# A decoder layer on eight cores: W_rs behind the conv units, h and r_conv split into high and low parts, nine ring buffers

### Which function is being tuned?

```
h   = RMSNorm_pre(x)
[u_ssm | g_ssm | xc | Bc | Cc | g_conv | r_ssm | r_conv] = h @ W_in
A:  S5 scan over u_ssm, y = Re(C s) + D u -> GELU -> GLU, times SiLU(g_ssm), @ W_ssm_out
B:  Bc * causal_dwconv3(Cc * xc), times SiLU(g_conv), @ W_conv_out
merge = sigmoid(r_ssm) * yA + sigmoid(r_conv) * yB ; o = merge @ W_o
x   = x + RMSNorm_post(o)
x   = x + RMSNorm_ple((p @ W_ple) * sigmoid(x @ W_ple_gate))
```

### Which lines change?

rc is split into high and low parts like the output projections, and so is this core's h (`hx_hi`, `hx_lo`). ScalarE puts rc's copies between the copies of the earlier blocks' states, VectorE its subtractions ahead of each half of the tree. W_rs goes from before the bc units to behind the last cc unit, in the list of loads and on TensorE; the four `outputs` move to behind bc 6, xc 0, cc 1 and xc 3. The tail's ring has nine buffers instead of seven. The reciprocal root in the norms of o and of the last product has other constants and one dependent step less, and the order of splits around them differs. The warm-up has 18 matmuls instead of 22, the wait ahead of the gate 4 instead of 3.

```diff
-    for name in ("rc", "rs"):
-        units += natural(name, 0, D) + natural(name, 1, D)
+    units += natural("rc", 0, D) + natural("rc", 1, D)
     units += channels("bc", KD)
     for pair in range(KD // 2):
         units += [(name, 2 * pair + i) for name in ("xc", "cc") for i in range(2)]
+    units += natural("rs", 0, D) + natural("rs", 1, D)
...
-    RAW, RING, TAIL_RING = 14, 4, 7
+    RAW, RING, TAIL_RING = 14, 4, 9
...
-    WARM_UP, IN_WAIT = 22, 3
+    WARM_UP, IN_WAIT = 18, 4
...
+                    elif u[0] == "rc":
+                        n = gate_units.index(u)
+                        if n >= EARLY:
+                            wait_used(act, gate_units[n - EARLY])
+                        elif n >= 4:
+                            wait_side(act, ("v", G // 4 - 1))
+                        else:
+                            wait_used(act, ("x", NPRIOR))
+                            wait_side(act, ("e_t", G // 4 - 1))
...
+            S.activation(hx_hi[:], hx[:, :, HALO:TX], ACT.Copy).then_inc(hx_hi_done, 1)
             for b in range(8):
                 powers_out(b)
             for b in range(8):
                 v_out(b)
+                if b % 2:
+                    hi_upto((gate_units[b // 2], None))
             silu_gc(1)
+            hi_upto((gate_units[EARLY - 1], None))
...
+            hi_upto((gate_units[-1], None))
             sigmoid_gate("rc", 0)
             sigmoid_gate("rc", 1)
             gelu(0)
-            sigmoid_gate("rs", 0)
...
-                yield ts(c, a, -0.5 * RMS_SCALE * RMS_SCALE, ALU.mult)
-                yield stt(b, o, a, o, ALU.mult, ALU.mult)
-                yield stt(b, b, -10.0 / 3.0, b, ALU.add, ALU.mult)
-                yield stt(o, b, 5.0, o, ALU.add, ALU.mult)
-                yield stt(b, o, c, o, ALU.mult, ALU.mult)
-                yield stt(o, b, 1.5, o, ALU.add, ALU.mult)
+                yield stt(a, o, a, o, ALU.mult, ALU.mult)
+                stt(b, a, -4.244913303814371, a, ALU.add, ALU.mult)
+                yield stt(c, a, -0.9041567578535628, a, ALU.add, ALU.mult)
+                yield stt(o, b, 5.27246465847167, o, ALU.add, ALU.mult)
+                yield stt(o, c, 1.7088872095281746, o, ALU.add, ALU.mult)
...
+            V.tensor_tensor(hx_lo[:], hx[:, :, HALO:TX], hx_hi[:].bitcast(f32), ALU.subtract).then_inc(hx_split, 1)
             c_blocks()
+            lo_tail(*gate_units[3])
             for half in range(2):
+                if half == 1:
+                    lo_tail(*gate_units[7])
                 pairs = slice(PAIRS // 2 * half, PAIRS // 2 * (half + 1))
...
             states(1)
             y_in(0)
+            gate_product(0)
+            gate_product(1)
             states(2)
...
-            native_rows("rc", {})
-            native_rows("rs", {(0, 2): first_outputs, (1, 2): lambda: outputs(1)})
-            channel_units("bc", 0, KD, {4: lambda: outputs(2)})
+            pe.wait_ge(hx_split, 1)
+            for half in range(2):
+                o = opened(("rc", half))
+                for kk in range(KD // 2):
+                    natural_unit(("rc", half, kk), o, hx_hi, hx_lo, KD)
+            channel_units("bc", 0, KD, {6: first_outputs})
+            between = {("xc", 0): 1, ("cc", 1): 2, ("xc", 3): 3}
             for pair in range(KD // 2):
                 for name in ("xc", "cc"):
                     for i in range(2):
                         channel_unit((name, 2 * pair + i), own_and_halo, KD, TX)
-                    if (name, pair) == ("xc", 0):
-                        outputs(3)
+                    if (name, pair) in between:
+                        outputs(between[name, pair])
+            native_rows("rs")
             pe.wait_ge(y1_ready, KS)
```

More of the change, by code:

```diff
@@ L58 @@
 TAIL = ("co", "so", "wo", "ple", "gate")
-SPLIT = ("x", "xs", "wu") + TAIL
+SPLIT = ("x", "xs", "wu", "rc") + TAIL
 NATURAL = ("rc", "rs") + TAIL
@@ L85, in build_block @@
     AX = mybir.AxisListType
-    RAW, RING, TAIL_RING = 14, 4, 7
+    RAW, RING, TAIL_RING = 14, 4, 9
     NORM_PARTS = [(0, 2), (2, NPRIOR + 1)]
     SQ_RING = 6
-    RMS_SCALE = 0.375
-    WARM_UP, IN_WAIT = 22, 3
+    RMS_SCALE = 0.273285
+    WARM_UP, IN_WAIT = 18, 4
     weight_index = {u: w for w, u in enumerate(WEIGHT_UNITS)}
@@ L97, in build_block @@
     BANKS += [(("gc", 1), (2,)), (("gs", 0), (3,)), (("bu", 0), (4, 5, 6, 7)), (("rc", 0), (0,)), (("rc", 1), (1,))]
-    BANKS += [(("rs", 0), (2,)), (("y", 0), (3,)), (("bu", 1), (4, 5, 6, 7)), (("rs", 1), (0,)), (("bc", 0), (1,))]
-    BANKS += [(("bc", 1), (2,)), (("xc", 0), (0,)), (("cc", 0), (4,)), (("xc", 1), (5,)), (("cc", 1), (6,))]
-    BANKS += [(("xc", 2), (7,)), (("cc", 2), (0,)), (("xc", 3), (1,)), (("cc", 3), (2,)), (("glu", 0), (3,))]
+    BANKS += [(("bc", 0), (2,)), (("bc", 1), (0,)), (("y", 0), (3,)), (("bu", 1), (4, 5, 6, 7)), (("xc", 0), (1,))]
+    BANKS += [(("cc", 0), (2,)), (("xc", 1), (1,)), (("cc", 1), (0,)), (("xc", 2), (1,)), (("cc", 2), (4,))]
+    BANKS += [(("xc", 3), (5,)), (("cc", 3), (6,)), (("rs", 0), (7,)), (("rs", 1), (0,)), (("glu", 0), (3,))]
     BANKS += [(("co", 0), (4,)), (("so", 0), (5,)), (("co", 1), (6,)), (("m_t", 0), (3,)), (("so", 1), (7,))]
@@ L122, in build_block @@
     PIECES += [(u, None) for u in UNITS if u[0] == "x"]
-    PIECES += [(u, None) for u in UNITS if u[0] in TAIL]
+    gate_units = [u for u in UNITS if u[0] == "rc"]
     tail_units = [u for u in UNITS if u[0] in TAIL]
+    PIECES += [(u, None) for u in gate_units + tail_units]
     piece_count = {piece: n + 1 for n, piece in enumerate(PIECES)}
@@ L138, in build_block @@
         raw = [at(f"raw{i}", 4 * i, [P, 1024]) for i in range(RAW)]
-        RING_KB = [56, 64, 72, 80, 164, 88, 96]
-        ring_hi = [at(f"ring_hi{i}", RING_KB[i], [P, 1024], f32r) for i in range(TAIL_RING)]
-        ring_lo = [at(f"ring_lo{i}", RING_KB[i] + 4, [P, 1024], f32r) for i in range(TAIL_RING)]
+        HI_KB = [56, 64, 72, 80, 164, 88, 96, 160, 108]
+        LO_KB = [60, 68, 76, 84, 168, 92, 100, 104, 112]
+        ring_hi = [at(f"ring_hi{i}", HI_KB[i], [P, 1024], f32r) for i in range(TAIL_RING)]
+        ring_lo = [at(f"ring_lo{i}", LO_KB[i], [P, 1024], f32r) for i in range(TAIL_RING)]
+        hx_hi = at("hx_hi", 80, [P, KD, NT], f32r)
+        hx_lo = at("hx_lo", 84, [P, KD, NT], f32r)
+        EARLY = 7
+        EARLY_KB = [164, 176, 184, 132]
+        early_hi = ring_hi[0:3] + [at(f"early_hi{i}", EARLY_KB[i], [P, 1024], f32r) for i in range(4)]
+        early_lo = ring_lo[0:3] + [at(f"early_lo{i}", EARLY_KB[i] + 4, [P, 1024], f32r) for i in range(4)]
         wu_hi = at("wu_hi", 88, [P, KD, SSM_W], f32r)
@@ L149, in build_block @@
         s_i = [at(f"s_i{i}", 102 + 4 * i, [P, 4, NT]) for i in range(2)]
-        og = at("og", 104, [P, D])
-        sig_e = at("sig_e", 108, [P, D])
+        og = at("og", 180.5, [P, D])
         sg = at("sg", 114, [P, KD, NT])
@@ L193, in build_block @@
         b_c = at("b_c", 160, [P, 2, KS, P])
-        xt_hi = at("xt_hi", 180.5, [P, KD, NT], f32r)
+        xt_hi = at("xt_hi", 196.5, [P, KD, NT], f32r)
         xt_lo = at("xt_lo", 172, [P, KD, NT], f32r)
@@ L210, in build_block @@
         e_val = at("e_val", 176, [P, D])
+        sig_e = e_val
         e_gain = at("e_gain", 184.5, [P, D])
@@ L290, in build_block @@
         sig_ready = sem("sig_ready")
+        hx_hi_done = sem("hx_hi_done")
+        hx_split = sem("hx_split")
         y_read = sem("y_read")
@@ L331, in hi_lo @@
                 return flat(wu_hi[:, cols, :]), flat(wu_lo[:, cols, :])
+            if u[0] == "rc":
+                n = gate_units.index(u) % EARLY
+                return early_hi[n][:], early_lo[n][:]
             return ring_hi[ring_slot(u)][:], ring_lo[ring_slot(u)][:]
@@ L407, in _ @@
                     sp.dma_start(b_c[:], b_blk).then_inc(b_loaded, 16)
-                if u == ("glu", 0):
+                if u == ("co", 1, 0):
                     sp.wait_ge(state_ready, KS)
                     sp.dma_start(post_row[:], post_norm.partition_broadcast(P)).then_inc(rows_loaded, 16)
-                if u == ("co", 0, 2):
+                if u == ("co", 1, 2):
                     sp.dma_start(ple_row[:], ple_norm.partition_broadcast(P)).then_inc(rows_loaded, 16)
-                if u == ("co", 1, 0):
+                if u == ("so", 1, 0):
                     sp.dma_start(x_own[:], x_nat).then_inc(rows_loaded, 16)
@@ L482, in hi_upto @@
                         else:
-                            wait_used(act, ("x", NPRIOR))
+                            wait_used(act, gate_units[-1])
                             if n >= RING:
@@ L589, in _ @@
             S.activation(flat(u_f[:]), ps(("u_t", 0)), ACT.Copy).then_inc(u_f_ready, 1)
+            act.wait_ge(hx_ready, 1)
+            wait_used(act, ("x", NPRIOR))
+            S.activation(hx_hi[:], hx[:, :, HALO:TX], ACT.Copy).then_inc(hx_hi_done, 1)
             for b in range(8):
@@ L611, in _ @@
             xc_copy(0)
+            xc_copy(1)
```

(70 more changed lines are left out.)

### Where does the old version spend its time?

How to read it: one execution, slowest core, us unless ns; L and a number is a source line. 1 busy time by engine, 2 the same in 40 slices (tenths; PEclk the granted TensorE clock), 3 DMA queues, 4 the chain that set the end, 5 groups by cost and what they waited for, 6 DMA issues and landing times.

```text
span 220.4 us, 3799 instructions; the slowest of 8 cores (219.0 to 220.4 us)
## 1 busy us (share of the span) xinstructions
PE 209.2 (95%) x1428; PEld 175.8 (80%) x1428; DVE 186.1 (84%) x464; ACT 90.4 (41%) x153; POOL 1.8 (1%) x8
## 2 busy tenths in 40 slices
PE   8999998999999999999999999999999999979970
PEld 8988886888999997444549998999998888766860
DVE  0668999999995999999999999617579999989955
ACT  2557487800838413001010100224369764867440
POOL 1000000100000000000000000000000000000000
PEclk9999999999999999999999999999999999996997
DMA  5999999999999489899989999999999999960002
GB/s 131 327 294 313 323 331 339 340 326 335 328 300 274 157 221 260 274 259 311 295 241 260 266 278 280 258 280 399 303 326 344 333 333 331 320 242 12 3 0 95
DMA packets 16866, 58.63 MB, mean 266 GB/s; under 512 B 1872, under 2 KB 2256, under 8 KB 16848
## 3 DMA queue, kind: packets, MB, share of 16 engines
q1 hardware_dynamic: 16704, 58.13, 84.4%
q10 hardware_dynamic: 144, 0.26, 0.4%
HBM read 57.86 MB, written 0.52 MB: 265 GB/s over the span
## 4 chain that ended last, share of the span: by engine, by line
PE 46%; DVE 38%; DMA 7%; issue 3%; ACT 2%; SPq 2%; DVEq 0%; ACTq 0%
PE banks L1305 18%; PE banks L1277 8%; PE banks L1278 8%; PE banks L1279 8%; DMA raw<-in_w_units 7%; DVE rot L1041 5%; DVE rot L705 5%; DVE tree L705 4%; DVE ring_lo L705 2%; SPq L433 2%; PE banks L1376 2%; PE banks L1392 1%; DVE s_i L1061 1%; DVE rot L1029 1%; DVE tree L961 1%
## 5 line engine op out<-in xcount | busy, mean ns | idle before, releaser
L1305 PEld LDWEIGHTS banks<-hx,raw 128*128 128x128 f32 x576 | 65.0, 191 | 1.1 <-issue 0.9
L1305 PE MATMUL banks<-hx,raw 128*128 128x128 f32 (+1 forms) x576 | 65.7, 275 | 0.0
L705 DVE TENSOR_TENSOR ring_lo<-raw,ring_hi 128x1024 fp32r<-128x1024 f32 (+1 forms) x41 | 45.1, 1129 | 7.1 <-ACT ring_hi L486 6.6
L486 ACT ACTIVATE ring_hi<-raw 128x1024 fp32r<-128x1024 f32 (+1 forms) x41 | 38.4, 976 | 7.8 <-DMA raw<-in_x_slabs 3.8
L1317 PE MATMUL banks<-raw,hx 128*128 128x512 f32 x64 | 28.3, 597 | 0.0
L1317 PEld LDWEIGHTS banks<-raw,hx 128*128 128x128 f32 x64 | 11.9, 190 | 14.3 <-issue 14.1
L542 ACT ACTIVATE gelu_part<-gelu_part 128x128 f32<-128x128 f32 x4 | 1.2, 309 | 35.0 <-DVE gelu_part L1097 35.0
L1277 PE MATMUL banks<-wu_hi,ring_hi 128*128 128x512 f32 x32 | 12.6, 393 | 0.8 <-DVE ring_lo L705 0.8
L1278 PE MATMUL banks<-wu_lo,ring_hi 128*128 128x512 f32 x32 | 12.5, 390 | 0.0
L1279 PE MATMUL banks<-wu_hi,ring_lo 128*128 128x512 f32 x32 | 12.5, 389 | 0.0
L1041 DVE TENSOR_TENSOR_SCAN rot<-small,rot 128x128 f32<-128x128 f32 x32 | 12.4, 458 | 0.0
(11 more groups left out here) (189 smaller groups left out, 362.4 us busy)
## 6 DMA issues: line engine op xcount, KB each, us to landing
raw<-in_w_units SPq DMA_DIRECT2D x87, 512.0 KB, 9.6
rows_x<-in_x_rows SPq DMA_DIRECT2D x8, 512.0 KB, 18.4
raw<-in_x_blocks SPq DMA_DIRECT2D x4, 512.0 KB, 19.9
raw<-in_x_slabs SPq DMA_DIRECT2D x3, 512.0 KB, 12.5
hx<-in_x_ext SPq DMA_DIRECT2D x1, 520.0 KB, 21.7
b_c<-in_b_blk SPq DMA_DIRECT2D x1, 512.0 KB, 8.2
post_row<-in_post_norm SPq DMA_DIRECT2D x1, 512.0 KB, 7.8
ple_row<-in_ple_norm SPq DMA_DIRECT2D x1, 512.0 KB, 8.8
```

The source lines that it names most:

```text
L486: S.activation(hi[:, cols], raw_piece(piece), ACT.Copy).then_inc(hi_done, 1)
L705: return V.tensor_tensor(o, a, b, op)
L1305: last = M.matmul(o[:, cols], w[:, at_k:at_k + P], moving(k), start=(k == 0), stop=(k == k_count - 1))
```

### How long did it take before?

| | |
|---|---|
| median of 3 runs | 221.74 us (221.73 to 221.76) |
| profiled execution, its own time | 222.19 us |
| its span on the slowest core | 220.4 us |
| TensorE matmul busy | 209.2 us (95%) |
| VectorE busy | 186.1 us (84%) |
| ScalarE busy | 90.4 us (41%) |
| data moved | 58.63 MB, mean 266 GB/s |
| chain that ended last, by engine | TensorE 46%, VectorE 38%, DMA 7%, issue 3% |

### What was expected?

TensorE and VectorE were to take turns at setting the time: output projections about 4.5 us later, 1 us returned near the end, giving 225.2 us, 8 times in 10 between 220.5 and 228.0.

### Did it help?

Slower: a run takes 2.9% more time than it did.

| | before | after |
|---|---|---|
| median | 221.75 us (221.73 to 221.79, 4 runs) | 228.22 us (226.99 to 229.02, 4 runs) |
| ratio, 95% interval | | 1.0287 [1.0234, 1.0339] |
| profiled execution, its own time | 222.19 us | 228.76 us |
| its spans, 8 cores | 219.0 to 220.4 us | 222.6 to 227.0 us |
| first W_rc matmul to first output projection, every core | 78.5 us | 82.5 to 82.8 us |

A forecast was written before the change was run, and what follows sets the result against it.

The forecast's parts named there:

- VectorE's scans come too late: On VectorE, split pieces delay the tree of earlier blocks; the first scan starts near 103 us instead of 91.45.
- Splitting r_conv: On TensorE, 48 split matmuls take 11.0 us where 16 native ones take 13.9, 2.9 us less.
- about 4.5 us for this stretch: Up to the output projections: they start near 169.5 us instead of 164.99, with 21.7 us of work behind the last state.
- the last scan state: On VectorE, awaited by TensorE: it moves from 134.8 us to about 148.
- The step that failed: Near the kernel's end, ahead of the gate: the deeper ring and shorter norm return 1 us.
- A part that was right in half: On VectorE: eight weight pieces and the rest of h add about 10.5 us; the fourth piece needs four ScalarE copies.
- The strongest way out: If VectorE's pieces find gaps and the last state moves under 8 us, TensorE alone sets the pace: about 218 us.

### Why was the prediction right in direction and too low?

**The main cause, as forecast: VectorE's scans come too late.** Splitting r_conv saved TensorE 2.8 us (from the start of W_rc to the first output projection 75.4 us in a kernel with the same matmuls where TensorE waits for nothing, 78.2 with W_rc unsplit). But it put eight subtractions, and waits for their copies, ahead of the tree of earlier states on VectorE, and the scans started 10.5 us later against TensorE's work. TensorE then waited 2.56, 1.34 and 0.28 us at the scans' outputs, and the granted clock fell to a mean of 0.69 behind the first waits, so that 32 small matmuls took 2.09 us instead of 1.17 and the next 48 took 6.78 instead of 5.63. Net, the stretch went from 78.5 to 82.5 us. With W_rc unsplit and all else as changed it took 78.2 us on every core, and the kernel's loss fell from 2.87% to 0.70% (223.39 us against 221.84).

The prediction had about 4.5 us for this stretch, by way of the last scan state: TensorE was to wait for it, and then do 21.7 us of work up to the output projections. The size came out near, 4.0 us, but by another path. TensorE's waits stood at the first state and the second scan; the last state was ready at 145.2 us, and TensorE came to it at 145.9 without waiting, because the earlier waits and the slower matmuls behind them had already put it back.

**The clock was not in the sum.** The prediction counted waits, not slower matmuls behind them. After 2.12 us of waiting for the SSM output, matmuls of 512 columns started 0.42 us apart, against 0.23 otherwise; the mean granted clock from 175.9 to 179.5 us was 0.53, and 1.00 in the 4.5 us of work behind. The Trainium skill, in "TensorE: Matmul & The Clock Gate", section "What's actually happening", says that the throttled clock is the default state and that activity releases it. The trace agrees: the clock fell behind the idle time and came back with TensorE at work.

**The step that failed: the end, which was to give back 1 us.** The prediction took a deeper ring and a shorter norm as a small gain. From the gate, the first matmul of W_ple_gate, to the end of the span the kernel did gain 0.45 us (20.26 to 19.81 on the slowest core). But ahead of that it lost: the SSM output's projection started 5.6 to 7.8 us behind the conv projection instead of 5.6, and the following stretch took 32.0 us on the slowest core instead of 29.8 (30.1 to 30.2 on the others). On the slowest core the tail, from the first output projection to the end, took 59.6 us instead of 55.7. That is 4.0 lost where 1 gained was forecast, and it carried the time past the range.

What did it is the order of the splits that came with the deeper ring. The change puts nine copies of weights ahead of the GLU gate in ScalarE's list where six stood before, and as many subtractions in VectorE's, so the SSM output waited for weights of the conv projection's second half, which it does not need; the last of them landed 3.4 us behind the first output projection. With the gate put back ahead of those three weights, and W_rs and the ring left as changed, the SSM projection started 5.6 us behind the conv projection on the two cores that kept the full clock, as before the change; with W_rc unsplit as well, the spans were 217.0 to 219.7 us, no longer than the 218.5 to 220.1 before the change. The prediction asked what the ring gives and not what the new order makes the gate wait for.

**A part that was right in half.** The prediction named both the subtractions' time and their waiting for ScalarE, but summed them as one row of work, about 10.5 us back to back. With the subtractions cut to 16 of 1024 columns in the same place, the stretch still took 80.9 us, since VectorE waited 0.72, three times 1.64 and 3.54 us in their place; with these small subtractions moved behind the tree's halves it took 75.4 and the kernel 220.17 us. The opening table of "TensorE: Matmul & The Clock Gate" in the Trainium skill gives VectorE and ScalarE strict first-in, first-out queues. The trace agrees: the tree stood behind those subtractions though it needs none of them.

**The strongest way out did not come about.** Its condition was that the last state move less than 8 us; it moved from 134.8 to 145.2 us, 10.4. What it said of the time then, about 218 us, is shown in direction only: with the scans out of the way, in the kernel that leaves nearly all of W_rc's low parts out, the time fell by 0.65%, to 220.17 us, since the end still lost time there (5.7 to 9.4 us between the two projections instead of 5.6).

### What carries over to other kernels?

Before moving work from the busiest engine to the next one, lay out the second engine's list in time: a piece costs its own length and also every wait that it brings to its place in the list, and with its length removed the wait can hold the same chain back. Put work that waits for a late transfer behind everything in the list that does not need it. When a deeper ring lets work move forward in a list, look at what now stands behind it, and at when the load that it waits for lands.

### What did the runs show of the hardware?

A stall of TensorE costs more than its length here: waits of 4.2 us in the scan stretch came with about 2.6 us more in slower matmuls (0.5 in the first outputs, 0.9 in the scan inputs, 1.2 in the next 48 matmuls), and with a DMA that fell from 323 to 156 GB/s, where the kernel with W_rc unsplit and no wait moved 304 and 233. With the GLU gate behind the late weights the times differ from core to core and from run to run: 226.99 to 229.02 us after against 221.73 to 221.79 before, with the SSM projection 5.6 us behind the conv projection on one core and 7.8 on another. The load of a 512 KB weight unit took 9.9 us from issue to landing before the change and 11.9 after it, for the same unit.
